# Expert gate and up products of a mixture-of-experts trunk: half of the contraction as three float32r products of split operands

## The chip, the cores and the metric

The kernel runs on one core of one Trainium2 chip. The metric is the device time of one execution in microseconds (us). A profiled execution gives the trace from which all rows below come. The engines are PE (matrix products), ACT (activation functions and copies), DVE (elementwise work), POOL (here it starts the row gathers) and SP (here it starts most DMA transfers). Each works through its own list of instructions in order, and waits on counters (semaphores) that other engines or landed transfers raise.

## The reference

A two-layer trunk over 2048 tokens of width 1024. Each layer has a token mixer (first mLSTM, then dilated attention) and a channel mixer, which is a mixture of 32 experts. Each token picks one group of experts and two experts in it. The part that matters here is the expert itself, run on blocks of 128 token rows of one expert (`MOE_HIDDEN` is 256, `d` is 1024):

```
h = x * (1.0 + sc2) + sh2
...
def run(args):
    xb, e = args
    return (jax.nn.silu(xb @ w_gate[e]) * (xb @ w_up[e])) @ w_down[e]
...
x = layer_norm(ALPHA * x + (1.0 + g2) * y, ln_g[l, 1], ln_b[l, 1])
```

All values are float32.

## The kernel before, in words

The kernel is a chain of phases: projections, mixer, what follows the mixer, and the experts, for each of the two layers. The change lies in the experts phase, function `experts`, with its routing helper `Route`, which sorts the tokens into blocks before the expert loop starts.

After routing, a loop runs over NB = 63 blocks b in each of the two layers, so over 126 blocks. For one block:

- POOL gathers 128 token rows into `xg` (L1502).
- PE turns them (`transposes`, L1522, 8 small products). ACT (L1588, the first four of eight pieces) and DVE (L1644, the other four) scale them into `hT`; each of these steps is called `rows`.
- PE makes the gate and up products (`gate_up`, L1533): eight float32 products over the contraction index k, each 128x128 by 128x512, into one PSUM bank `gu`. They are made in two halves of four, with the turning of the block before (`act_transposes`, L1541) between the halves.
- ACT takes Silu of the gate part (L1610), DVE multiplies with the up part (L1673) into `a`. PE turns `a`; DVE splits the turned `a` into a rounded float32r part and the remainder (`turned`, L1659 and L1661).
- The down weights are split the same way into `wds`: ACT writes the rounded part (`weights_hi`, L1595) and DVE the remainder (`weights_lo`, L1665). PE makes the down product as three float32r products per piece (`down`, L1551, 12 matmuls). DVE weights the result (`output`, L1653), ACT starts its store (`store`, L1604).

The order of one step b on each engine, written out by hand:

- PE: first half of gate/up of b; turning of `a` of b-1; second half of b; turning of the rows of b+1; down product of b-1.
- ACT: Silu of b; a small column copy; rows of b+1; weights_hi of b; store of b-1.
- DVE: turned of b-1; `a` of b; rows of b+1; weights_lo of b; output of b-1.
- SP: gate and up weights of b (2 x 1 MB, ring `wgu` of four blocks); then it waits until weights_lo of b-2 is done, because `wd` has only two buffers; then the down weights of b (1 MB).

The SP list is one queue. It reads:

```
wait_from(sp, gu_ready, b - WB + 1)
...
    sp.dma_start(wgu[:, j, :, n, :], ...).then_inc(gu_in[j], 16)
if not (isinstance(b, int) and b < 2):
    sp.wait_ge(wlo_ready, b - 1)
...
sp.dma_start(wd[:, j % 2, :, :], ...).then_inc(wd_in[j % 2], 16)
```

So the gate and up weights of a block are issued right behind the down weights of the block before it, and both are released by the same weights_lo.

Of the kernel before, what the change touches and what calls it, by code (L numbers as in the profile page):

```python
# [17 lines left out]
P = 128  # L18
# [3 lines left out]
NT = S // P  # L22
KD = D // P
# [1183 lines left out]
class Route:  # L1207

    QN, NV = 4, 4

    def __init__(self, nc, d, ph, lg, ident, wds, y, rank, total, be_row, tok, sums, be):
        self.nc, self.d, self.lg, self.ident, self.tok, self.sums, self.be = nc, d, lg, ident, tok, sums, be
        self.iota_blk, self.mats, self.tok_row = ph.sb("iota", [P, NE + NBP]), ph.sb("mats", [P, 2 * P]), ph.sb("tok_row", [P, NT + P])
        self.iota, self.blk = self.iota_blk[:, 0:NE], self.iota_blk[:, NE:NE + NBP]
# [3 lines left out]
        self.eq = y[:, :, :].rearrange("p a n -> p (a n)").rearrange("p (n b) -> p n b", b=NBP)  # L1218
        self.ohr = ph.sb("ohr", [P, 2 * NT, P], F32R)
        self.rank, self.total = rank, total  # L1220
        self.slot, self.be_row = ph.ps("slot", [P, self.NV, NBP]), be_row
        self.gpad = ph.sb("gpad", [P, NT, 8])
        self.gval, self.gidx = ph.sb("gval", [P, NT, 8]), ph.sb("gidx", [P, NT, 8], U32)
        self.gf, self.pg = ph.sb("gf", [P, NT]), ph.sb("pg", [P, NT])
        self.eg, self.oh4, self.pen = ph.sb("eg", [P, NT, MG]), ph.sb("oh4", [P, NT, MG]), ph.sb("pen", [P, NT, MG])
        self.masked = ph.sb("masked", [P, NT, NE])
        self.val, self.idx = ph.sb("val", [P, NT, 8]), ph.sb("idx", [P, NT, 8], U32)
# [9 lines left out]
        self.dest = ph.sb("dest", [P, NT, NE])  # L1237
        self.destf, self.desti = ph.sb("destf", [P, NT, 2]), ph.sb("desti", [P, NT, 2], I32)
# [184 lines left out]
def experts(nc, d, l, lg):  # L1423
# [4 lines left out]
    with Phase(nc, f"ex{l}") as ph:  # L1428
# [26 lines left out]
        wd_in, stored = ([ph.sem(f"{n}{j}") for j in range(2)] for n in ("wd_in", "stored"))  # L1455
        whi_ready, wlo_ready = ph.sem("whi_ready"), ph.sem("wlo_ready")
        x_in = d["pool_dma"](f"ex{l}")
        route = Route(nc, d, ph, lg, ident, wds, y, acc[0], acc[1], gu[0][0:1, 0, 0:NBP], tok, sums, be)
        views = [d[n][l].rearrange("e (p k) n -> e p k n", p=P) for n in ("moe_w_gate", "moe_w_up", "moe_w_down")]

        with nc.Block() as block:
# [51 lines left out]
            def _(pe):  # L1513
# [63 lines left out]
            def _(act):  # L1577
# [27 lines left out]

                def step(b, j, first, last):
# [12 lines left out]
                step(0, 0, True, False)  # L1619
                with act.Fori(0, (NB - 3) // 2) as i:  # L1620
                    for j in range(2):
                        step(i * 2 + j + 1, (j + 1) % 2, False, False)
                step(NB - 2, 1, False, False)
                step(NB - 1, 0, False, True)
                store(NB - 1, 0)
# [4 lines left out]
            def _(dve):  # L1630
# [51 lines left out]
                with dve.Fori(0, (NB - 3) // 2) as i:
                    for j in range(2):
                        step(i * 2 + j + 1, (j + 1) % 2, False, False)
                step(NB - 2, 1, False, False)
                step(NB - 1, 0, False, True)
                turned(NB - 1)
# [1014 lines left out]
```

## Time and profile before

| what | value |
|---|---|
| median of 3 runs | 4338.2 us (4337.43 to 4338.21) |
| the profiled execution's own time | 4343.49 us |
| its span in the trace | 4341.7 us |
| PE busy | 3820.0 us, 88% of the span |
| DVE busy | 2163.3 us, 50% |
| ACT busy | 1434.4 us, 33% |
| mean data rate over the span | 219 GB/s |

The span is the time from the first to the last recorded instruction. The busy share of an engine is a mean over all phases; what one phase waits for is read in that phase. The expert loops fill about 1236 to 1924 us and 3544 to 4234 us of the span.

### The profile page before, as it was taken

The page shows a single profiled execution, that of the slowest core. Times are in us where ns is not written, and L with a number is a line of the kernel's source. Part 1 is how long each engine was busy: PE and PEld are TensorE (multiplying, and loading weights), DVE is VectorE, ACT ScalarE, POOL GpSimd, SP SyncE. Part 2 cuts the span into 40 slices and gives each one's busy share as a digit, 9 for nine tenths or more (in the row PEclk, how much of TensorE's full clock was granted, in tenths as well). Part 3 has the DMA queues.
Part 4 walks back from the last instruction along what each step waited for, and adds up shares of the span by engine and source line. Part 5 has one row for each costly group of instructions (what it writes and reads, how often), then busy time and mean ns, then how long its engine had stood idle before and what let it go on. Part 6 is the DMA issues. An engine that isn't in the chain of part 4 may idle for free. (4 is left out here: it accounts for less than half of the span.)

```text
span 4341.7 us, 53941 instructions
## 1 busy us (share of the span) xinstructions
PE 3820.0 (88%) x17338; PEld 2823.4 (65%) x17338; DVE 2163.3 (50%) x4777; ACT 1434.4 (33%) x3066; POOL 500.1 (12%) x457
## 2 busy tenths in 40 slices
PE   6999797979779999967998989979996959999990
PEld 3888675868645555546886767868785735555550
DVE  4222313865445555546754333225436845555557
ACT  2222213622233333331212113226574433333334
POOL 0010000000001111114530003321000001111103
PEclk8999897989879999988998999989997969999995
DMA  7343314633179999975547533234355349999988
GB/s 253 126 135 116 127 69 140 197 132 103 56 270 391 389 391 389 390 288 186 180 125 229 170 128 92 72 108 144 119 168 169 129 172 388 392 388 391 388 319 324
DMA packets 651696, 949.09 MB, mean 219 GB/s; under 512 B 31977, under 2 KB 522361, under 8 KB 630309
## 3 DMA queue, kind: packets, MB, share of 16 engines
q1 hardware_dynamic: 596570, 770.89, 51.6%
q0 software_dynamic: 27360, 99.63, 5.9%
q10 hardware_dynamic: 27632, 76.87, 4.5%
q8 instruction: 73, 1.20, 0.1%
q14 instruction: 61, 0.50, 0.0%
HBM read 745.37 MB, written 201.93 MB: 218 GB/s over the span
## 5 line engine op out<-in xcount | busy, mean ns | idle before, releaser
L1533 PE MATMUL ex_gu<-ex_wgu,ex_hT 128*128 128x512 f32 x2016 | 910.7, 595 | 6.9 <-ACT ex_hT L1588 6.9
L1533 PEld LDWEIGHTS ex_gu<-ex_wgu,ex_hT 128*128 128x128 f32 x2016 | 374.8, 191 | 383.8 <-issue 369.5
L1665 DVE TENSOR_TENSOR ex_wds<-ex_wd,ex_wds 128x2048 fp32r<-128x2048 f32 x126 | 288.9, 2293 | 248.2 <-ACT ex_wds L1595 248.2
L1551 PE MATMUL ex_acc<-ex_wds,ex_aT 128*128 128x512 f32 x1512 | 385.7, 404 | 7.7 <-DVE ex_aT L1661 7.7
L2242 PE MATMUL pvo_mm<-pvo_ws,pvo_hT 128*128 128x512 f32 x1536 | 362.0, 395 | 8.7 <-POOL pvo_hT L2393 8.7
L2242 PEld LDWEIGHTS pvo_mm<-pvo_ws,pvo_hT 128*128 128x128 f32 x1536 | 289.1, 190 | 72.9 <-POOL pvo_hT L2393 9.6
L1610 ACT ACTIVATE ex_sg<-ex_gu 128x256 f32<-128x256 f32 x126 | 48.5, 385 | 828.5 <-PE ex_gu L1533 828.5
L1551 PEld LDWEIGHTS ex_acc<-ex_wds,ex_aT 128*128 128x128 f32 x1512 | 278.3, 191 | 65.5 <-DVE ex_aT L1661 8.1
L982 PE MATMUL am_acc<-am_ws,am_yT 128*128 128x512 f32 x1152 | 293.2, 410 | 20.8 <-issue 15.0
L2242 PE MATMUL pq_mm<-pq_ws,pq_hT 128*128 128x512 f32 x1152 | 270.1, 395 | 21.4 <-POOL pq_hT L2393 21.4
L2242 PE MATMUL pv_mm<-pv_ws,pv_hT 128*128 128x512 f32 x1152 | 270.1, 395 | 15.7 <-DVE pv_hT L2366 13.0
L2242 PE MATMUL pk_mm<-pk_ws,pk_hT 128*128 128x512 f32 x1152 | 275.1, 397 | 4.7 <-DVE pk_hT L2366 2.5
L982 PEld LDWEIGHTS am_acc<-am_ws,am_yT 128*128 128x128 f32 x1152 | 219.0, 194 | 71.4 <-issue 22.3
L2242 PEld LDWEIGHTS pv_mm<-pv_ws,pv_hT 128*128 128x128 f32 x1152 | 218.0, 190 | 71.0 <-issue 14.6
L2242 PEld LDWEIGHTS pq_mm<-pq_ws,pq_hT 128*128 128x128 f32 x1152 | 218.1, 191 | 67.7 <-issue 19.0
L2242 PEld LDWEIGHTS pk_mm<-pk_ws,pk_hT 128*128 128x128 f32 x1152 | 217.5, 191 | 50.4 <-DVE pk_hT L2366 2.9
L1595 ACT ACTIVATE ex_wds<-ex_wd 128x2048 fp32r<-128x2048 f32 x126 | 242.7, 1926 | 0.0
L2619 DVE CUSTOM_DVE_ANT_0 at_pr<-at_bs,at_band 128x256 f32<-128x256 f32 (+1 forms) x384 | 117.7, 362 | 213.2 <-PE at_bs L2537 213.0
L1673 DVE TENSOR_TENSOR ex_a<-ex_sg,ex_gu 128x256 f32<-128x256 f32 x126 | 53.0, 421 | 331.3 <-ACT ex_sg L1610 331.3
L1588 ACT ACTIVATE ex_hT<-ex_tp,ex_cols 128x128 f32<-128x128 f32 x504 | 190.2, 459 | 81.7 <-PE ex_tp L1522 81.7
L389 PE MATMUL pqk_mm<-pqk_hT,pqk_ws 128*128 128x512 f32 x768 | 181.3, 398 | 24.4 <-DVE pqk_hT L456 24.4
L2585 ACT ACTIVATE at_pr<-at_pr,at_o 128x256 f32<-128x256 f32 (+1 forms) x384 | 146.9, 451 | 129.8 <-DVE at_o L2619 129.7
(355 smaller groups left out, 5373.7 us busy)
## 6 DMA issues: line engine op xcount, KB each, us to landing
ex_wgu<-in_moe_w_gate_dram SPq DMA_DIRECT2D x126, 1024.0 KB, 8.9
ex_wgu<-in_moe_w_up_dram SPq DMA_DIRECT2D x126, 1024.0 KB, 12.2
ex_wd<-in_moe_w_down_dram SPq DMA_DIRECT2D x126, 1024.0 KB, 6.4
ybuf_scratch<-ex_y ACTq DMA_DIRECT2D x126, 512.0 KB, 6.5
pv_m_w<-in_ada_w_dram SPq DMA_DIRECT2D x16, 1536.0 KB, 7.8
pvo_r_w<-in_ada_w_dram SPq DMA_DIRECT2D x32, 512.0 KB
vo_scratch<-pvo_vo SPq DMA_DIRECT2D x16, 1024.0 KB, 3.9
x_scratch<-am_x SPq DMA_DIRECT2D x32, 512.0 KB, 2.9
```

Of the source, the lines that this page charges most:

```text
L389: ins = nc.tensor.matmul(out_bank, ws[:, b, k, cols], hT[:, j, a, k, :], start=(k == 0 and n == 0), stop=(k == KD - 1 and n == 2))
L982: ins = nc.tensor.matmul(acc[j][half][:, :], yT[:, j, a, k, :], ws[:, b, k, half * CH:(half + 1) * CH], start=(k == 0 and n == 0), stop=(k ...
L1533: ins = nc.tensor.matmul(gu[j][:, :, :], hT[:, j, k, :], wgu[:, jw, k, :, :], start=(k == 0), stop=(k == KD - 1))
L1551: ins = nc.tensor.matmul(acc[half][:, :], aT[:, hi_a, k, :], wds[:, j, hi_w, k, half * CH:(half + 1) * CH], start=(k == 0 and n == 0), sto ...
L1588: ins = nc.scalar.activation(hT[:, j, k, :], tp[0][:, k, :], ACT.Identity, bias=cols[:, 0, k:k + 1], scale=cols[:, 1, k:k + 1])
L1595: nc.scalar.activation(wds[:, j, 0, :, :], wd[:, j, :, :], ACT.Copy).then_inc(whi_ready, 1)
L1610: nc.scalar.activation(sg[:, :], gu[j][:, 0, :], ACT.Silu).then_inc(sg_ready, 1)
L1665: nc.vector.tensor_tensor(wds[:, j, 1, :, :], wd[:, j, :, :], wds[:, j, 0, :, :], ALU.subtract).then_inc(wlo_ready, 1)
L1673: nc.vector.tensor_tensor(a[:, :], sg[:, :], gu[j][:, 1, :], ALU.mult).then_inc(a_ready, 1)
L2242: ins = nc.tensor.matmul(mm[g][:, :], hT[:, j, a, k, :], ws[:, b, k, g * CH:(g + 1) * CH], start=(k == 0 and n == 0), stop=(k == KD - 1 an ...
L2585: nc.scalar.activation(part, part, ACT.Exp, scale=-1.0, bias=o[:, x.par, x.blocks[jb], hh, DH + 1:DH + 2]).then_inc(p_ready, 1)
L2619: nc.vector.tensor_tensor_reduce(out=pr[:, x.n % 2, 2 * hh + jb, 0:n], in0=bs[x.n % 2][hh][:, jb, 0:n], in1=band[:, 2 * P - n:2 * P], scal ...
```

## The change

The contraction index k has eight values. For k = 4 to 7 the products stay float32, on `hT` and `wgu` as they are, and they now come first. For k = 0 to 3 the weights are split into a rounded float32r part `wh` and the remainder `wl`, and the scaled token rows into `hs[:, :, 0]` and `hs[:, :, 1]`; each k then takes three float32r products (rounded by rounded, rounded rows by weight remainder, row remainder by rounded weights). The splits are made by ACT (the rounded parts: `gate_up_hi` for the weights, one more copy in `rows`) and DVE (the remainders: `gate_up_lo`, one more subtraction in `rows`). The weights of block b+2 are split in step b, after the down weights of b. SP's and POOL's lists are unchanged. The loops of ACT and DVE are written out four steps at a time instead of two. To make room, `Route`'s scratch tiles are laid over tiles of the expert loop.

```diff
         wgu = ph.sb("wgu", [P, WB, KD, 2, HID])
+        KR = KD // 2
+        wh, wl = (ph.sb(n, [P, 2, KR, 2, HID], F32R) for n in ("wh", "wl"))
+        hs = ph.sb("hs", [P, 2, 2, KR, P], F32R)
...
                     if half == 0:
-                        pe.wait_ge(hT_act, b + 1)
                         pe.wait_ge(hT_dve, b + 1)
...
-                    for k in range(half * 4, half * 4 + 4):
-                        ins = nc.tensor.matmul(gu[j][:, :, :], hT[:, j, k, :], wgu[:, jw, k, :, :], start=(k == 0), stop=(k == KD - 1))
-                    if half:
+                        for k in range(KR, KD):
+                            nc.tensor.matmul(gu[j][:, :, :], hT[:, j, k, :], wgu[:, jw, k, :, :], start=(k == KR), stop=False)
+                    else:
+                        pe.wait_ge(hlo_ready, b + 1)
+                        pe.wait_ge(glo_ready, b + 1)
+                        for k in range(KR):
+                            low = wl[:, j, k, :, :]
+                            nc.tensor.matmul(gu[j][:, :, :], hs[:, j, 0, k, :], wh[:, j, k, :, :], start=False, stop=False)
+                            nc.tensor.matmul(gu[j][:, :, :], hs[:, j, 0, k, :], low, start=False, stop=False)
+                            ins = nc.tensor.matmul(gu[j][:, :, :], hs[:, j, 1, k, :], wh[:, j, k, :, :], start=False, stop=(k == KR - 1))
...
                     ins.then_inc(hT_act, 1)
+                    act.wait_ge(hT_act, b + 1)
+                    nc.scalar.activation(hs[:, j, 0, :, :], hT[:, j, 0:KR, :], ACT.Copy).then_inc(hhi_ready, 1)
+
+                def gate_up_hi(b, j, jw):
+                    act.wait_ge(gu_in[jw], (32 // WB) * (b - jw) + 32)
+                    nc.scalar.activation(wh[:, j, :, :, :], wgu[:, jw, 0:KR, :, :], ACT.Copy).then_inc(ghi_ready, 1)
...
                     weights_hi(b, j)
+                    if not (isinstance(b, int) and b >= NB - 2):
+                        gate_up_hi(b + 2, j, (jw + 2) % WB)
                     if not first:
                         store(b - 1, 1 - j)
 
+                gate_up_hi(0, 0, 0)
+                gate_up_hi(1, 1, 1)
                 rows(0, 0)
...
                     ins.then_inc(hT_dve, 1)
+                    dve.wait_ge(hhi_ready, b + 1)
+                    nc.vector.tensor_tensor(hs[:, j, 1, :, :], hT[:, j, 0:KR, :], hs[:, j, 0, :, :], ALU.subtract).then_inc(hlo_ready, 1)
+
+                def gate_up_lo(b, j, jw):
+                    dve.wait_ge(ghi_ready, b + 1)
+                    raw = wgu[:, jw, 0:KR, :, :]
+                    nc.vector.tensor_tensor(wl[:, j, :, :, :], raw, wh[:, j, :, :, :], ALU.subtract).then_inc(glo_ready, 1)
...
                     weights_lo(b, j)
                     if not first:
                         output(b - 1, 1 - j)
-
+                    if not (isinstance(b, int) and b >= NB - 2):
+                        gate_up_lo(b + 2, j, (jw + 2) % WB)
```

ACT, one step of the expert loop, before (`ex_sg` is Silu, `ex_hT` the rows of the next block, `ex_wds` weights_hi):

```order
259 L1610 ACTIVATE ex_sg<-ex_gu 128x256
260 L1599 ACTIVATE ex_wcol<-ex_sums 128x1
261 L1588 ACTIVATE ex_hT<-ex_tp,ex_cols 128x128 x4
262 L1595 ACTIVATE ex_wds<-ex_wd 128x2048
263 L1604 DMA ybuf_scratch<-ex_y 128x1024
```

ACT, one step of the same loop now, from the rows of the next block to the following Silu (`ex_hs` is the rounded copy of the rows, `ex_wh` that of the weights of b+2):

```order
282 L1604 ACTIVATE ex_hs<-ex_hT 128x512
283 L1611 REGISTER_ALU
284 L1614 ACTIVATE ex_wds<-ex_wd 128x2048
285 L1608 ACTIVATE ex_wh<-ex_wgu 128x2048
286 L1623 ISA
287 L1623 DMA ybuf_scratch<-ex_y 128x1024
288 L1644 REGISTER_ALU
289 L1644 COMPARE_AND_BRANCH
290 L1630 ACTIVATE ex_sg<-ex_gu 128x256
```

Two copies have come into the step, and the second, of the weights of b+2, stands ahead of the store and of the next Silu.

DVE, one step of the expert loop, before (`ex_aT` is turned, `ex_y` output):

```order
561 L1659 CAST ex_aT<-ex_at 128x256
562 L1661 TENSOR_TENSOR ex_aT<-ex_at,ex_aT 128x256
563 L1673 TENSOR_TENSOR ex_a<-ex_sg,ex_gu 128x256
564 L1644 TENSOR_SCALAR ex_hT<-ex_tp,ex_cols 128x128 x4
565 L1665 TENSOR_TENSOR ex_wds<-ex_wd,ex_wds 128x2048
566 L1653 SCALAR_TENSOR_TENSOR ex_y<-ex_acc,ex_wcol,ex_gain 128x512 x2
567 L1659 CAST ex_aT<-ex_at 128x256
```

DVE, one step now (`ex_hs` is the remainder of the rows, `ex_wl` that of the weights of b+2):

```order
561 L1706 TENSOR_TENSOR ex_a<-ex_sg,ex_gu 128x256
562 L1669 TENSOR_SCALAR ex_hT<-ex_tp,ex_cols 128x128 x4
563 L1672 TENSOR_TENSOR ex_hs<-ex_hT,ex_hs 128x512
564 L1697 TENSOR_TENSOR ex_wds<-ex_wd,ex_wds 128x2048
565 L1685 SCALAR_TENSOR_TENSOR ex_y<-ex_acc,ex_wcol,ex_gain 128x512 x2
566 L1675 REGISTER_ALU
567 L1677 TENSOR_TENSOR ex_wl<-ex_wgu,ex_wh 128x2048
568 L1691 CAST ex_aT<-ex_at 128x256
```

Two subtractions have come into the step, and the one of the weights of b+2 stands between output and the next turned.

## Rows read from the trace of the kernel before

**Rows 1.** Windows: busy us of each engine, granted clock, DMA share, GB/s.

```profile
1302.00:1736.00 434.00, 434.00 (x1530) 258.26 (x1529) 249.53 (x404) 151.52 (x280) 45.80 (x80) 1.00 1.04 390
1736.00:1960.00 224.00, 182.63 (x641) 109.64 (x639) 119.26 (x181) 75.82 (x128) 27.54 (x36) 0.91 0.90 335
```

**Rows 2.** Timeline, one block period: start us, us, engine, line, operation, idle before.

```profile
1501.74 1.05 PE L1522 MATMUL ex_tp<-ex_ident,ex_xg 128*128 128x128 f32 x8
...
1501.94 0.39 ACT L1610 ACTIVATE ex_sg<-ex_gu 128x256 f32<-128x256 f32 x1 [6.56 <-PE ex_gu L1533]
...
1502.52 2.63 PEld L1551 LDWEIGHTS ex_acc<-ex_wds,ex_aT 128*128 128x128 f32 x12
1502.55 3.02 PE L1551 MATMUL ex_acc<-ex_wds,ex_aT 128*128 128x512 f32 x12
1502.83 1.51 ACT L1588 ACTIVATE ex_hT<-ex_tp,ex_cols 128x128 f32<-128x128 f32 x4 [0.41 <-PE ex_tp L1522]
...
1504.22 1.93 ACT L1595 ACTIVATE ex_wds<-ex_wd 128x2048 fp32r<-128x2048 f32 x1
...
1505.42 3.59 PE L1533 MATMUL ex_gu<-ex_wgu,ex_hT 128*128 128x512 f32 x8
...
1506.18 2.29 DVE L1665 TENSOR_TENSOR ex_wds<-ex_wd,ex_wds 128x2048 fp32r<-128x2048 f32 x1 [1.98 <-ACT ex_wds L1595]
...
1508.39 1.40 DVE L1653 SCALAR_TENSOR_TENSOR ex_y<-ex_acc,ex_wcol,ex_gain 128x512 f32<-128x512 f32 x2
...
1509.07 3.60 PE L1533 MATMUL ex_gu<-ex_wgu,ex_hT 128*128 128x512 f32 x8
...
1509.71 0.41 DVE L1659 CAST ex_aT<-ex_at 128x256 fp32r<-128x256 f32 x1
...
1510.20 0.42 DVE L1661 TENSOR_TENSOR ex_aT<-ex_at,ex_aT 128x256 fp32r<-128x256 f32 x1
...
1512.51 1.05 PE L1522 MATMUL ex_tp<-ex_ident,ex_xg 128*128 128x128 f32 x8
```

**Rows 3.** Groups of lines in the whole trace: two operations on 128x512.

```profile
L2366 DVE TENSOR_TENSOR pv_hT<-pv_x,pv_hT 128x512 fp32r<-128x512 f32 x32 | 20.7, 689 | 6.3 <-ACT pv_hT L2283 6.3
...
L2283 ACT ACTIVATE pv_hT<-pv_x 128x512 fp32r<-128x512 f32 x32 | 18.3, 624 | 14.2 <-DMA pv_x<-x2T_scratch 11.1 <-DVE pv_vo L2352 3.1
```

**Rows 4.** Timeline of SP, the transfers issued in the same period.

```profile
1508.63 0.35 SPq L1480 DMA_DIRECT2D ex_wd<-in_moe_w_down_dram  x1
1509.83 0.55 SPq L1476 DMA_DIRECT2D ex_wgu<-in_moe_w_gate_dram  x1
1510.52 1.78 SPq L1476 DMA_DIRECT2D ex_wgu<-in_moe_w_up_dram  x1
```

**Rows 5.** Waits of SP's queue, 1300 to 1750 us: us in total, times, longest.

```profile
SPq L77 <- DVE ex_wds L1665: 322.5, 42, 8.2
```

**Rows 6.** DMA issues of the page: count, KB each, median us to landing.

```profile
ex_wgu<-in_moe_w_up_dram SPq DMA_DIRECT2D x126, 1024.0 KB, 12.2
```

**Rows 7.** Timeline of SP at the loop's start: the first issues, and those after a pause.

```profile
1211.65 0.65 SPq L1476 DMA_DIRECT2D ex_wgu<-in_moe_w_gate_dram  x1
...
1213.10 1.42 SPq L1480 DMA_DIRECT2D ex_wd<-in_moe_w_down_dram  x1
...
1224.05 4.42 SPq L1476 DMA_DIRECT2D ex_wgu<-in_moe_w_up_dram  x1
1250.99 0.34 SPq L1480 DMA_DIRECT2D ex_wd<-in_moe_w_down_dram  x1
...
1252.74 0.61 SPq L1476 DMA_DIRECT2D ex_wgu<-in_moe_w_up_dram  x1
```

**Rows 8.** DMA issues, of 1213.10 and of 1252.74 us: count, KB, us to landing.

```profile
ex_wd<-in_moe_w_down_dram SPq DMA_DIRECT2D x1, 1024.0 KB, 9.4
...
ex_wgu<-in_moe_w_up_dram SPq DMA_DIRECT2D x1, 1024.0 KB, 11.2
```

**Rows 9.** Timeline at the loop's start: the first rows on DVE.

```profile
1234.15 1.36 DVE L1644 TENSOR_SCALAR ex_hT<-ex_tp,ex_cols 128x128 f32<-128x128 f32 x4 [15.68 <-PE ex_tp L1522]
```

More of the change, by code:

```diff
@@ L1218, in __init__ @@
         self.eq = y[:, :, :].rearrange("p a n -> p (a n)").rearrange("p (n b) -> p n b", b=NBP)
-        self.ohr = ph.sb("ohr", [P, 2 * NT, P], F32R)
+        self.ohr = wh[:, :, :, :, :].rearrange("p a k g n -> p (a k g n)").rearrange("p (n r) -> p n r", r=P)
+        spare = xg[:, :, :].rearrange("p a n -> p (a n)").rearrange("p (a c e) -> p a c e", c=NT, e=NE)
         self.rank, self.total = rank, total
         self.slot, self.be_row = ph.ps("slot", [P, self.NV, NBP]), be_row
-        self.gpad = ph.sb("gpad", [P, NT, 8])
-        self.gval, self.gidx = ph.sb("gval", [P, NT, 8]), ph.sb("gidx", [P, NT, 8], U32)
+        early = y[:, 0, :].rearrange("p (a c n) -> p a c n", c=NT, n=8)
+        self.gpad, self.gval, self.val = early[:, 0], early[:, 1], early[:, 2]
+        self.gidx = ph.sb("gidx", [P, NT, 8], U32)
         self.gf, self.pg = ph.sb("gf", [P, NT]), ph.sb("pg", [P, NT])
-        self.eg, self.oh4, self.pen = ph.sb("eg", [P, NT, MG]), ph.sb("oh4", [P, NT, MG]), ph.sb("pen", [P, NT, MG])
-        self.masked = ph.sb("masked", [P, NT, NE])
-        self.val, self.idx = ph.sb("val", [P, NT, 8]), ph.sb("idx", [P, NT, 8], U32)
+        self.eg, self.oh4, self.pen = (y[:, 1, n * NT * MG:(n + 1) * NT * MG].rearrange("p (c g) -> p c g", g=MG) for n in range(3))
+        self.masked = spare[:, 0]
+        self.idx = ph.sb("idx", [P, NT, 8], U32)
         self.ef = ph.sb("ef", [P, NT, 2])
@@ L1230, in __init__ @@
         self.wt = ph.sb("wt", [P, NT, 2])
-        self.oh = [ph.sb(f"oh{j}", [P, NT, NE]) for j in range(2)]
-        self.both = ph.sb("both", [P, NT, NE])
-        self.restart, self.pre = ph.sb("restart", [P, NE, NT]), ph.sb("pre", [P, NE, NT])
+        self.oh = [spare[:, 1 + j] for j in range(2)]
+        self.both = spare[:, 3]
+        more = hT[:, :, :, :].rearrange("p a k t -> p (a k t)").rearrange("p (a n) -> p a n", a=4)
+        self.restart, self.pre = (more[:, i].rearrange("p (e c) -> p e c", c=NT) for i in range(2))
         self.cnti = ph.sb("cnti", [P, NE], I32)
@@ L1456, in experts @@
         whi_ready, wlo_ready = ph.sem("whi_ready"), ph.sem("wlo_ready")
+        ghi_ready, glo_ready, hhi_ready, hlo_ready = (ph.sem(s) for s in ("ghi_ready", "glo_ready", "hhi_ready", "hlo_ready"))
         x_in = d["pool_dma"](f"ex{l}")
-        route = Route(nc, d, ph, lg, ident, wds, y, acc[0], acc[1], gu[0][0:1, 0, 0:NBP], tok, sums, be)
+        route = Route(nc, d, ph, lg, ident, wds, y, wh, xg, hT, sg, a, acc[0], acc[1], gu[0][0:1, 0, 0:NBP], tok, sums, be)
         views = [d[n][l].rearrange("e (p k) n -> e p k n", p=P) for n in ("moe_w_gate", "moe_w_up", "moe_w_down")]
@@ L1604, in store, with step @@
                     act.dma_start(d["ybuf"][ds(b * P, P), :], y[:, j, :]).then_inc(stored[j], 16)
-                def step(b, j, first, last):
+                def step(b, jw, first, last):
+                    j = jw % 2
                     act.wait_ge(gu_ready, b + 1)
@@ L1614, in step @@
                     weights_hi(b, j)
+                    if not (isinstance(b, int) and b >= NB - 2):
+                        gate_up_hi(b + 2, j, (jw + 2) % WB)
                     if not first:
                         store(b - 1, 1 - j)
+                gate_up_hi(0, 0, 0)
+                gate_up_hi(1, 1, 1)
                 rows(0, 0)
                 step(0, 0, True, False)
[L1620 to L1624, printed above, removed]
+                with act.Fori(0, (NB - 3) // WB) as i:
+                    for j in range(WB):
+                        step(i * WB + j + 1, (j + 1) % WB, False, False)
+                for b in range((NB - 3) // WB * WB + 1, NB - 1):
+                    step(b, b % WB, False, False)
+                step(NB - 1, (NB - 1) % WB, False, True)
                 store(NB - 1, 0)
@@ L1665, in weights_lo, with step @@
                     nc.vector.tensor_tensor(wds[:, j, 1, :, :], wd[:, j, :, :], wds[:, j, 0, :, :], ALU.subtract).then_inc(wlo_ready, 1)
-                def step(b, j, first, last):
+                def step(b, jw, first, last):
+                    j = jw % 2
                     if not first:
@@ L1678, in step @@
                         output(b - 1, 1 - j)
+                    if not (isinstance(b, int) and b >= NB - 2):
+                        gate_up_lo(b + 2, j, (jw + 2) % WB)
+                gate_up_lo(0, 0, 0)
+                gate_up_lo(1, 1, 1)
                 rows(0, 0)
                 step(0, 0, True, False)
[L1682 to L1686, printed above, removed]
+                with dve.Fori(0, (NB - 3) // WB) as i:
+                    for j in range(WB):
+                        step(i * WB + j + 1, (j + 1) % WB, False, False)
+                for b in range((NB - 3) // WB * WB + 1, NB - 1):
+                    step(b, b % WB, False, False)
+                step(NB - 1, (NB - 1) % WB, False, True)
                 turned(NB - 1)
```

6 lines of the change are left out of this document (3 added, 3 removed).

## Prediction

> **What bounds the kernel now.** I read first the windows of the expert loop [rows 1]: between 1302 and 1736 us PE is busy 434.00 of 434.00 us at a granted clock of 1.00, with DVE at 249.53 us and ACT at 151.52. So PE bounds this stage, and nothing else in the program is touched. In the same row the transfers run at 390 GB/s with a DMA share of 1.04: they are nearly full as well, and that matters below.
>
> The timeline of one block comes next [rows 2]. The turning of the rows starts at 1501.74 and the next one at 1512.51, so one block takes 10.77 us. It splits into the turning (0.81 us, to 1502.55), the down product (2.87, to 1505.42), the first half of gate/up with the small turning of `a` behind it (3.65, to 1509.07) and the second half (3.44, to 1512.51). Nothing lies between them. ACT and DVE have slack: ACT idles 6.56 us before Silu, DVE 1.98 us before weights_lo.
>
> Last, SP's list. In this period SP issues down weights at 1508.63, gate weights at 1509.83 and up weights at 1510.52 [rows 4], right behind weights_lo, which ends at 1506.18 + 2.29 = 1508.47 [rows 2]; 42 times, for 322.5 us, SP waits for just that [rows 5]. Call the block whose second half of gate/up ends at 1512.51 block n. By the order of SP's list the transfers then issued are the down weights of n+1 and the gate and up weights of n+2. The up weights land 12.2 us later in the median [rows 6], so at 1522.7. PE needs them for the first half of n+2, at 1505.42 + 2 x 10.77 = 1526.96. Today they come 4.2 us early, and no one waits.
>
> **What the change does to PE.** It replaces four float32 products (3.44 us) by twelve float32r products of the same size. The down product's 12 weight loads take 2.63 us [rows 2], 0.22 each, so I take 2.64. PE's own sum falls to 10.77 - 3.44 + 2.64 = 9.97 us. That alone would be worth 0.80 us a block. The four float32 products that stay merely come first.
>
> **What it adds to ACT and DVE, per block.** ACT: a copy of 2048 columns (1.93, the price of weights_hi [rows 2]) and one of 512 (0.62 [rows 3]). DVE: a subtraction over 2048 (2.29 [rows 2]) and one over 512 (0.69 [rows 3]). By the first windows row DVE has 249.53 / 434.00 x 10.77 = 6.2 us of work a block and ACT 3.8; they become 9.2 and 6.3. Both still fit under 9.97 if they never wait. They will wait: this is where the forecast is decided.
>
> **The moved need.** The copy of the weights of n+2 stands in ACT's step n, after weights_hi of n. Silu of n starts at 1512.71 (1501.94 + 10.77). Rows of n+1 start 0.89 us after Silu and take 1.51, their copy 0.62, weights_hi 1.93: ACT reaches the new copy at 1512.71 + 4.95 = 1517.7. The weights land at 1522.7. The need has moved forward by 9 us, from 4.2 us after the landing to 5.0 before it. Behind the waiting copy in ACT's list stand the store and Silu of n+1; behind the subtraction in DVE's list stands turned of n, for which PE's down product waits. Since SP issues transfers only behind weights_lo, and weights_lo comes behind all this, the delay feeds itself: it is a closed loop, and its length sets the period.
>
> **The loop, over three blocks:**
> - end of weights_lo to the issue of the up weights: 1510.52 - 1508.47 = 2.05 [rows 2, 4]
> - landing: L, below
> - copy 1.93, subtraction 2.29, then turned, 1509.71 to 1510.62 = 0.91: together 5.13
> - PE: down 2.87, first half with turning 3.65, second half 2.64 = 9.16; this ends the gate/up product of the block whose weights landed
> - end of product to Silu 0.20, Silu to rows 0.89, rows 1.51, their copy 0.62, weights_hi 1.93, weights_lo 2.29 = 7.44, and SP is released again, now for the weights three blocks on
> - five handovers between engines of 0.04 (weights_hi ends at 1506.15, weights_lo starts at 1506.18): 0.2
>
> Sum: 23.98 + L per three blocks. L has bounds. The median under today's load is 12.2 [rows 6]. After a pause of 27 us in SP's issues (1224.05 to 1250.99 [rows 7]) the same order of down, gate and up met an empty queue, with gathers and stores beside it, and up still took 11.2 [rows 8]. With nothing beside it, the first 3 MB of the loop, issued from 1211.65, were there at 1213.10 + 9.4 = 1222.5, 10.85 us after the first issue [rows 7, 8]; up is issued 1.89 us after down [rows 4], which leaves L = 8.96. I take 11.2: a longer period drains the queue, but gather and store stay. So the period is (23.98 + 11.2) / 3 = 11.7 us, between 10.98 (L = 8.96) and 12.06 (L = 12.2). A shorter loop over two blocks (2.05 + L + 1.93, about 0.5 for store and column copy, then 7.24 from Silu to weights_lo) gives 22.9 / 2 = 11.5, so the longer one decides.
>
> **The sum.** 11.7 - 10.77 = 0.93 us a block. About 60 of the 63 blocks of each layer are under the loop (the first ones start with weights already loaded, the last two copy none): 120 x 0.93 = 112 us. The four new instructions ahead of the loop lie in a wait of 15.68 us for the gathered rows [rows 9]: 1.93 + 3 x 2.29 = 8.8 us at most, nothing if that wait stays; if the weights come late there it is some us, within the range. The scratch tiles laid over others, one wait fewer on PE and the longer written-out loops cost nothing that I can price: they hide in the same wait, or beside PE. The sum against the profiled execution: 4343.5 + 112 = 4455; the median of the runs stands 5.3 us under that execution's 4343.49, so **4450 us**, 2.6% slower. Ends: 120 x 0.21 = 25 gives 4363, 120 x 1.29 = 155 gives 4493. PE would now idle in each block; where it was busy 182.63 of 224.00 us the granted clock was 0.91 [rows 1], and PE's 9.16 us at that clock would add 0.9 / 3 x 120 = 36, so up to 4529.
>
> **Rivals.**
> - *The weights come in time, and the ACT-DVE chain sets the period.* If L were under about 7 us, what remains is a loop over two blocks: 0.20 + 0.89 + 1.51 + 0.62 + 1.93 to weights_lo, 2.29, output 1.32 (start to turned), subtraction 2.29, turned 0.91, PE 9.16, handovers 0.24 = 21.36, so 10.68 a block, 120 x 0.09 = 11 us less: 4327, 0.25% faster. This ends on the other side. For it: 390 GB/s need not be all the queue can carry. Against it: 11.2 us from an empty queue [rows 8]. It decides where 23.98 + L falls to 3 x 10.68, at L = 8.1, below every landing of the up weights that I have a row for. The Trainium skill ("DMA: Bandwidth & Descriptors", section "Where 436 GB/s comes from") sets the ceiling of the fabric at 435 GB/s; by it three megabytes drain in 7.2 us, an estimate from that page, up would land some 5.3 us after its issue, and this rival would hold. The trace speaks against so short a landing.
> - *PE's sum binds.* If ACT and DVE kept ahead of PE, the period would be 9.97 and the time 4338 - 120 x 0.80 = 4242. For it: the busy sums of 9.2 and 6.3 us fit. Against it: both loops above are longer, and DVE needs PE's turned block in every step.
> - *It hardly shows.* Gain on PE and loss in the loop cancel, period within 0.07 us of 10.77. It takes L near 8.4, below the bound from rows.
>
> **How the numbers follow.** The forecast, the loop through the landing of the weights, gets 0.80: the order of the lists leaves no way around it, only L and the clock are open. The chain without weights gets 0.11, and half of it falls within 0.2% (9 us, about what a measurement of this kernel can tell from no change). PE's sum gets 0.04, the cancelling 0.05. So faster 0.10, same 0.10, slower 0.80. The range runs from 4350, just under the loop's lower end, to 4515, near its upper end with a lower clock.
>
> **What would show it.** In the changed profile: a period of 11.0 to 12.1 us between turnings in the loop; ACT idle before the copy of the weights, released by the landing of `ex_wgu`; DVE idle before the subtraction `ex_wl`; PE idle before the down product, released by DVE's `ex_aT`; a data rate of about 360 GB/s; twelve products at 0.22 us. I am wrong if ACT's copy of the weights never waits for a transfer, or if PE stays without gaps.

## The result, and the profile after

The changed kernel takes **4561.9 us** (median of 4 runs, 4558.5 to 4563.8); the kernel before took 4338.2 us beside it. The ratio is 1.0507, with a 95% interval of 1.0495 to 1.0520: slower by 5.1%. The forecast was 4450 us, 2.6% slower, in a range of 4350 to 4515. The direction held; the loss is twice the forecast's.

From the page of the changed kernel, the costliest groups of the expert loop (instruction, count | busy us, mean ns of one | idle us before them, and what ended it):

```profile
L1564 PE MATMUL ex_acc<-ex_wds,ex_aT 128*128 128x512 f32 x1512 | 452.0, 456 | 220.4 <-DVE ex_aT L1693 220.4
...
L1608 ACT ACTIVATE ex_wh<-ex_wgu 128x2048 fp32r<-128x2048 f32 x126 | 241.0, 1912 | 521.5 <-DMA ex_wgu<-in_moe_w_up_dram 521.5
L1677 DVE TENSOR_TENSOR ex_wl<-ex_wgu,ex_wh 128x2048 fp32r<-128x2048 f32 x126 | 288.6, 2291 | 265.6 <-ACT ex_wh L1608 265.1
```

Read them from the second to the third to the first. ACT's new copy of the weights waits 521.5 us in all for the landing of the up weights. DVE's new subtraction then waits 265.1 us for that copy. PE's down product waits 220.4 us for the turned block, which stands behind the subtraction in DVE's list. The first row shows something else as well: 452.0 us of busy time for 1512 products, 66 us more than the 385.7 us that the page of before gives for the same products (L1551, with 7.7 us of idle time before them). The books of PE nearly close with this: 213 us of new idle time and 66 us of slower products, less 126 x 0.61 = 77 us that the float32r products save (3.44 us by [rows 2], 2.83 now), make 202 of the 219 us between the two profiled executions.

The windows of the changed kernel, the whole loop first and then four pieces of 3 us (busy us of PE, PEld, DVE, ACT, POOL; granted clock, DMA share, GB/s):

```profile
1302.00:1736.00 434.00, 371.68 (x1431) 261.76 (x1430) 306.56 (x410) 214.72 (x307) 44.32 (x68) 0.93 0.94 332
1455.00:1458.00 3.00, 0.80 (x8) 0.61 (x6) 0.71 (x1) 2.65 (x5) 1.14 (x2) 1.00 0.99 388
1458.00:1461.00 3.00, 0.43 (x1) 0.43 (x2) 2.83 (x5) 2.97 (x5) 0.00 (x0) 0.89 1.06 401
1461.00:1464.00 3.00, 3.00 (x9) 2.28 (x9) 3.00 (x6) 0.48 (x1) 0.00 (x0) 0.54 1.06 399
1464.00:1467.00 3.00, 3.00 (x10) 1.69 (x9) 2.33 (x3) 1.27 (x1) 0.00 (x0) 1.00 0.56 130
```

The down product in this stretch, from PE's timeline:

```profile
1460.57 4.50 PE L1564 MATMUL ex_acc<-ex_wds,ex_aT 128*128 128x512 f32 x12 [4.77 <-DVE ex_aT L1693]
```

Beside [rows 1], PE has lost 62 of its 434 us, the rate has fallen from 390 to 332 GB/s (the same bytes in longer blocks), and the clock is 0.93 instead of 1.00. The four short windows show where: PE idles for 4.77 us up to 1460.57, the clock falls to 0.54 in the window behind it, that is, to the lower of its two levels, 1.2 GHz, for nearly all of it, and is 1.00 again 3 us later. All of this falls on the down product.

One turn of the loop, from the timelines of SP, ACT, DVE and PE (start, us, engine, line, operation, idle before):

```profile
1480.79 0.73 SPq L1483 DMA_DIRECT2D ex_wgu<-in_moe_w_up_dram  x1
...
1493.04 1.91 ACT L1608 ACTIVATE ex_wh<-ex_wgu 128x2048 fp32r<-128x2048 f32 x1 [6.59 <-DMA ex_wgu<-in_moe_w_up_dram]
...
1494.98 2.29 DVE L1677 TENSOR_TENSOR ex_wl<-ex_wgu,ex_wh 128x2048 fp32r<-128x2048 f32 x1 [4.88 <-ACT ex_wh L1608]
1497.18 0.42 DVE L1691 CAST ex_aT<-ex_at 128x256 fp32r<-128x256 f32 x1
1497.68 0.42 DVE L1693 TENSOR_TENSOR ex_aT<-ex_at,ex_aT 128x256 fp32r<-128x256 f32 x1
...
1498.16 4.49 PE L1564 MATMUL ex_acc<-ex_wds,ex_aT 128*128 128x512 f32 x12 [4.70 <-DVE ex_aT L1693]
1502.49 3.59 PE L1539 MATMUL ex_gu<-ex_wgu,ex_hT 128*128 128x512 f32 x8
...
1508.89 1.05 PE L1529 MATMUL ex_tp<-ex_ident,ex_xg 128*128 128x128 f32 x8
...
1509.09 0.39 ACT L1630 ACTIVATE ex_sg<-ex_gu 128x256 f32<-128x256 f32 x1 [3.11 <-PE ex_gu L1547]
...
1513.98 2.29 DVE L1697 TENSOR_TENSOR ex_wds<-ex_wd,ex_wds 128x2048 fp32r<-128x2048 f32 x1 [1.11 <-ACT ex_wds L1614]
...
1518.95 1.12 SPq L1483 DMA_DIRECT2D ex_wgu<-in_moe_w_up_dram  x1
```

It is the loop of the forecast: landing, copy, subtraction, turned, down product, both halves of gate/up, Silu, weights_lo, the next issue. It takes 38.16 us for three blocks, where the forecast had 35.18 with its L:

| piece | forecast | this turn |
|---|---|---|
| L, issue of the up weights to ACT's copy | 11.2 | 12.25 |
| copy, subtraction, turned | 5.13 | 5.12 |
| down product | 2.87 | 4.33 |
| first half with turning, second half | 6.29 | 6.40 |
| end of product to end of weights_lo | 7.44 | 7.38 |
| to the next issue of the up weights | 2.05 | 2.68 |
| handovers named apart | 0.2 | in the pieces |

Over a longer stretch, Silu starts at 1306.17 and, 39 blocks on, at 1798.55:

```profile
1306.17 0.37 ACT L1630 ACTIVATE ex_sg<-ex_gu 128x256 f32<-128x256 f32 x1
...
1798.55 0.37 ACT L1630 ACTIVATE ex_sg<-ex_gu 128x256 f32<-128x256 f32 x1
```

That is 12.63 us a block, against the forecast's 11.7. With the forecast's own 120 blocks it makes 120 x (12.63 - 10.77) = 223 us; the loss is 224 us by the medians and 219 between the two profiled executions. So the count of blocks was about right, and the miss is in the period.

### The profile page after: what moved, and what is told of

The parts are those of the page before. It is cut to its first block and busy times, and to the rows that moved or that the text cites. A ratio compares the mean times of both kernels' runs of the same rounds, so it can differ in the third digit from the quotient of the medians.

```text
span 4560.4 us, 55275 instructions
## 1 busy us (share of the span) xinstructions
PE 3820.7 (84%) x17842; PEld 2971.3 (65%) x17842; DVE 2515.7 (55%) x5029; ACT 1745.9 (38%) x3318; POOL 527.6 (12%) x457
## 5 line engine op out<-in xcount | busy, mean ns | idle before, releaser
L1564 PE MATMUL ex_acc<-ex_wds,ex_aT 128*128 128x512 f32 x1512 | 452.0, 456 | 220.4 <-DVE ex_aT L1693 220.4
L1564 PEld LDWEIGHTS ex_acc<-ex_wds,ex_aT 128*128 128x128 f32 x1512 | 326.0, 223 | 308.2 <-DVE ex_aT L1693 236.4
L1539 PE MATMUL ex_gu<-ex_wgu,ex_hT 128*128 128x512 f32 x1008 | 457.6, 597 | 11.6 <-DVE ex_hT L1669 11.6
L1608 ACT ACTIVATE ex_wh<-ex_wgu 128x2048 fp32r<-128x2048 f32 x126 | 241.0, 1912 | 521.5 <-DMA ex_wgu<-in_moe_w_up_dram 521.5
L1677 DVE TENSOR_TENSOR ex_wl<-ex_wgu,ex_wh 128x2048 fp32r<-128x2048 f32 x126 | 288.6, 2291 | 265.6 <-ACT ex_wh L1608 265.1
L1539 PEld LDWEIGHTS ex_gu<-ex_wgu,ex_hT 128*128 128x128 f32 x1008 | 193.1, 192 | 206.8 <-issue 187.2
L1545 PE MATMUL ex_gu<-ex_wh,ex_hs 128*128 128x512 f32 x504 | 209.0, 415 | 0.0
```

The lines of the kernel that those rows point to most:

```text
L1545: nc.tensor.matmul(gu[j][:, :, :], hs[:, j, 0, k, :], wh[:, j, k, :, :], start=False, stop=False)
L1564: ins = nc.tensor.matmul(acc[half][:, :], aT[:, hi_a, k, :], wds[:, j, hi_w, k, half * CH:(half + 1) * CH], start=(k == 0 and n == 0), sto ...
L1608: nc.scalar.activation(wh[:, j, :, :, :], wgu[:, jw, 0:KR, :, :], ACT.Copy).then_inc(ghi_ready, 1)
L1677: nc.vector.tensor_tensor(wl[:, j, :, :, :], raw, wh[:, j, :, :, :], ALU.subtract).then_inc(glo_ready, 1)
```

## Experiments

In all of them "the loop's period" is the mean distance of Silu starts between 1300 and 1800 us, and L the mean time from the issue of the up weights to ACT's copy of them, where that copy waited for them. In the changed kernel these are 12.63 and 11.89 us.

### Is it the place of the weights in SP's list?

`e1_gu_ahead` changes SP's list alone: the gate and up weights of b come ahead of the down weights of b-1, so they are issued one block earlier.

```diff
+                def down_weights(b, j):
                     if not (isinstance(b, int) and b < 2):
                         sp.wait_ge(wlo_ready, b - 1)
                         settle(sp, waited)
...
                     for j in range(WB):
                         step(i * WB + j, j)
+                        down_weights(i * WB + (j - 1), (j - 1) % WB)
```

> The changed kernel with SP's list alone reordered: the gate and up weights of a block are issued one block earlier (behind the down weights of two blocks before it, not of the one before it). Theory 'landing' (ACT waits for weights that SP issues too late, and the loop through that landing sets the period): the wait of ACT's weight copy goes from 521 us to under 30, PE's gaps before the down product shrink to about 0.5 us, full clock, and the chain of ACT and DVE without the weights is left: 10.7 us a block, 4326 us, between 4310 and 4350. Rival 'work' (the four new ACT and DVE instructions and their handovers fill the period): no change, 12.5 us a block, over 4500 us. Rival 'clock' (PE at half clock after its gaps is the main price): the gaps behind DVE's order stay, over 4430 us.

Measured: 4319.2 us, ratio to the kernel before 0.9942 [0.9926, 0.9959]; period 10.57 us. Windows and ACT's timeline of this kernel:

```profile
1302.00:1736.00 434.00, 419.48 (x1727) 295.65 (x1727) 365.51 (x493) 255.23 (x370) 47.10 (x82) 1.00 1.05 397
```

```profile
1483.21 1.90 ACT L1619 ACTIVATE ex_wh<-ex_wgu 128x2048 fp32r<-128x2048 f32 x1
1488.50 0.39 ACT L1641 ACTIVATE ex_sg<-ex_gu 128x256 f32<-128x256 f32 x1 [3.40 <-PE ex_gu L1558]
1493.28 1.89 ACT L1619 ACTIVATE ex_wh<-ex_wgu 128x2048 fp32r<-128x2048 f32 x1
1499.55 0.39 ACT L1641 ACTIVATE ex_sg<-ex_gu 128x256 f32<-128x256 f32 x1 [4.38 <-PE ex_gu L1558]
...
1509.61 0.39 ACT L1641 ACTIVATE ex_sg<-ex_gu 128x256 f32<-128x256 f32 x1 [3.40 <-PE ex_gu L1558]
```

The copy has no idle time before it, the clock is back at 1.00, and 243 us are gone by one change of order. What is left is the first rival of the forecast, the chain of ACT and DVE over two blocks: 10.68 us worked out, 10.57 measured; 4327 us forecast for it, 4319 measured. Its steps alternate, 11.05 and 10.06 us from Silu to Silu, as a chain over two blocks does.

`e2_before_gu_ahead` makes the same edit in the kernel before, as a control.

> The kernel before with the same reorder of SP's list. Theory 'landing': there the weights land 4 us before PE needs them, so an earlier issue is worth nothing: within 0.2% of 4338 us (4329 to 4347), 10.77 us a block. Rival: the earlier issue bunches the transfers and makes the down weights late: slower by 0.3% or more. Rival: the reorder is itself a gain, whatever the change does: faster by 0.3% or more.

4342.5 us, ratio 0.9997 [0.9987, 1.0006]: no difference. Where nobody waits for the weights, their order is worth nothing.

`e4_gu_before_down` keeps the release of the changed kernel and only swaps what follows it: gate and up weights first, then the down weights. The diff is against `e1_gu_ahead`.

```diff
-                    wait_from(sp, gu_ready, b - WB + 1)
+                    if not (isinstance(b, int) and b < 3):
+                        sp.wait_ge(wlo_ready, b - 2)
+                        settle(sp, waited)
```

> The changed kernel, where the gate and up weights of a block are released by the same weights_lo as now, but stand in SP's list ahead of the down weights that stood ahead of them. Theory 'landing': the three-block loop loses the issue and the drain of 1 MB (weights_lo to issue of up about 1.5 us for 2.05 to 2.7, landing about 9 us for 12), some 3.5 us in all, so 1.2 us a block and a little more where PE no longer falls to half clock: 11.2 to 11.4 us a block, 4390 to 4420 us. Rival 'work': no change, over 4540 us. Rival 'clock': as 'work', unless PE's gaps vanish.

4486.7 us, 1.0332 [1.0315, 1.0349], period 11.81, L 10.89. The direction is as expected, the size is not: 1 MB fewer ahead of the up weights brings them only 1.0 us sooner. The early release matters more than the place in the queue.

### Is it DVE's order?

`e6_turned_first` leaves SP alone and moves `turned` of b ahead of the subtraction of the weights of b+2, so that the down product no longer stands behind the landing.

```diff
-                    if not first:
-                        turned(b - 1)
-
...
                         output(b - 1, 1 - j)
+                    turned(b)
                     if not (isinstance(b, int) and b >= NB - 2):
                         gate_up_lo(b + 2, j, (jw + 2) % WB)
```

> The changed kernel; on DVE alone `turned` of b is moved ahead of the subtraction of the weights of b+2, SP's list untouched. Loop theory: PE's down product then no longer waits for the landing; the two-block loop over ACT remains (2.05 + L + 1.93 + 0.5 + 7.24 = 11.72 + L over two blocks), with L of 11.2 to 11.9 a period of 11.5 to 11.8 against 12.55, so 4562 - 126 x 0.75 to 1.05 = 4430 to 4470 us, and no half clock ahead of the down product because PE's gap moves. Rival (the landing alone sets the pace, whatever DVE's order): 4562 us, no change.

4475.3 us, 1.0315 [1.0298, 1.0333]; period 11.82 with L 12.22. PE's wait ahead of the down product is gone, and every down product in the stretch is at 3.0 us. PE now waits ahead of the first half of gate/up, for the rows:

```profile
1509.38 3.70 PE L1539 MATMUL ex_gu<-ex_wgu,ex_hT 128*128 128x512 f32 x8 [1.92 <-DVE ex_hT L1669]
```

The two-block loop over ACT remains, as expected: (11.72 + 12.22) / 2 = 11.97 worked out, 11.82 measured, and the time lies 5 us above the expected span because L did not fall. So about two fifths of the loss (87 of 224 us, the slow down products included) hung on the way from the landing over DVE to PE; the other way, over ACT's own list, keeps the rest.

`e3_no_weight_split` takes the splits of the weights out of the loop.

```diff
-                        pe.wait_ge(glo_ready, b + 1)
+                        pe.wait_ge(glo_ready, min(b + 1, 2) if isinstance(b, int) else 2)
...
-                    if not (isinstance(b, int) and b >= NB - 2):
-                        gate_up_hi(b + 2, j, (jw + 2) % WB)
...
-                    if not (isinstance(b, int) and b >= NB - 2):
-                        gate_up_lo(b + 2, j, (jw + 2) % WB)
```

> The changed kernel without the split of the gate and up weights after the first two blocks of each layer (ACT's 1.9 us copy and DVE's 2.3 us subtraction are left out; the products use the split weights of the first two blocks); SP's list as in the changed kernel. Theory 'landing': ACT no longer waits for weights, and either PE's own sum is left (10.07 us a block, the shortest step seen in e5; 4250 us) or the transfers at their best rate so far of 404 GB/s (10.4 us a block, 4290 us). Which of the two it is tells what bounds e5. Rival 'work of the small splits' (copies of the rows and their handovers also set the period): over 4400 us.

4292.6 us, 0.9886 [0.9866, 0.9905]; period 10.38 at 404 GB/s and a DMA share of 1.05. All of the loss hangs on the two instructions that split the weights. Without them the loop is still not at PE's own sum; it stops at a rate of 404 GB/s, which comes back below.

### What does the lower clock cost?

The down product at 4.33 us instead of 2.87 is 1.46 us in a turn of three blocks. To tell that price from the rest, small float32 products without use were put into PE's gap, first 12 of them.

```diff
                     if not first:
+                        for _ in range(12):
+                            nc.tensor.matmul(route.slot[:, 0:2, :], ident[:, :], ident[:, :], start=True, stop=True)
                         down(b - 1, 1 - j)
```

> The changed kernel, and on PE twelve small 128x128 products more in every block, ahead of the down product; nothing reads their result. Theory 'clock in the loop' (behind a gap of some 4.7 us one down product in three runs at half clock, 4.3 us for 2.9, inside the loop over three blocks): the fillers take 1.2 us a block out of that gap, PE stays at full clock, the loop loses about 1.4 us per three blocks: more work and yet faster by 40 to 60 us, 4500 to 4520 us, granted clock of the loop up from 0.93 to 0.98 or more. Rival (the clock falls beside the loop, not in it): same time, or slower by up to 126 x 1.2 = 150 us where PE's own sum counts.

4585.1 us, 1.0559 [1.0542, 1.0577]: a miss, and one of the experiment. The 12 products took 2.6 us in every block, more than twice what I had priced, so PE was busy for 434.00 of 434.00 us and its own sum, 12.74 us, became the period. This says nothing about the clock. So 4 and 8 products were tried.

> The changed kernel with 4 small float32 products without use (0.22 us each by the run with 12, so 0.87 us a block, PE's own sum 10.94) in PE's gap ahead of the down product. If the half clock behind that gap is what lengthens the loop by 1.46 us per three blocks, and PE's shorter gap (about 3.9 instead of 4.7 us) keeps the clock up: a period of about 12.06, 4500 us, and down products of 3.0 us behind a gap. If the clock falls behind the shorter gap as well: 4562 within 10 us and down products of 4.3 to 4.5 still there.

With 4: 4537.2 us, 1.0454 [1.0436, 1.0471]; period 12.34 in the mean. Within this one run, the loop goes in two ways. From PE's timeline, down products:

```profile
1405.02 3.04 PE L1564 MATMUL ex_acc<-ex_wds,ex_aT 128*128 128x512 f32 x12 [1.44 <-DVE ex_aT L1695]
1416.01 2.99 PE L1564 MATMUL ex_acc<-ex_wds,ex_aT 128*128 128x512 f32 x12
...
1476.92 3.01 PE L1564 MATMUL ex_acc<-ex_wds,ex_aT 128*128 128x512 f32 x12 [0.56 <-DVE ex_aT L1695]
1490.05 4.61 PE L1564 MATMUL ex_acc<-ex_wds,ex_aT 128*128 128x512 f32 x12 [1.91 <-DVE ex_aT L1695]
...
1527.80 4.61 PE L1564 MATMUL ex_acc<-ex_wds,ex_aT 128*128 128x512 f32 x12 [2.25 <-DVE ex_aT L1695]
...
1752.58 4.61 PE L1564 MATMUL ex_acc<-ex_wds,ex_aT 128*128 128x512 f32 x12 [3.05 <-DVE ex_aT L1695]
```

From 1405.02 to 1476.92 no down product is slow, and six blocks take 71.90 us, 11.98 each. From 1490.05 to 1752.58 each third one takes 4.6 us, and 21 blocks take 262.53 us, 12.50 each. The difference, 0.52 a block or 1.56 in three, is the price of one slow product, 1.6 us.

> The same with 8 products: 1.73 us a block, PE's own sum 11.80, gap about 3 us. Theory of the half clock: a period of about 12.06, 4500 us, granted clock 1.00 in the loop. Rival (the loop is set by landings alone, and the clock costs nothing): 4562 us with the clock at 1.00.

With 8: 4524.1 us, 1.0423 [1.0406, 1.0440], no down product above 3.06 us between 1300 and 1800 us, windows:

```profile
1302.00:1736.00 434.00, 425.59 (x2060) 318.96 (x2059) 311.28 (x421) 223.94 (x320) 63.31 (x71) 1.00 0.99 341
```

So 38 us came back with the clock at 1.00, where some 60 were expected. The period is 12.27 and L has risen to 12.36 us; with that L and the turn's other pieces (with 2.87 for the down product, 2.21 us to the issue) the loop gives (12.36 + 5.12 + 2.87 + 6.40 + 7.38 + 2.21) / 3 = 12.11; the 0.16 us a block beyond that is not accounted for. The longer landing alone takes back (12.36 - 11.89) / 3 x 120 = 19 us of what the clock gave. The loop is still bound by the landing: ACT waits 161.0 us for it between 1400 and 1800 us.

### What sets the landing?

`e8_half_down_weights` loads half of the down weights:

```diff
-                    sp.dma_start(wd[:, j % 2, :, :], ...
+                    m = JH if isinstance(b, int) and b < WB else 1
+                    sp.dma_start(wd[:, j % 2, 0:m, :], ...
```

> The changed kernel, where from the fifth block of each layer on only half of the down weights are loaded (512 KB of 1 MB); the products use what the buffer held. Theory 'landing': the up weights stand behind them in the queue and land 1.3 us sooner (512 KB at 390 GB/s), so the three-block loop loses 1.3 us and some half clock: 0.4 to 0.6 us a block, 50 to 75 us faster, 4490 to 4510 us. Rival 'work' (ACT and DVE work sets the period): within 0.3% of 4562 us.

4547.1 us, 1.0472 [1.0451, 1.0493]; L 11.80, hardly below 11.89. A miss. The windows of this kernel:

```profile
1302.00:1736.00 434.00, 382.41 (x1474) 268.29 (x1473) 313.68 (x421) 221.34 (x316) 56.05 (x70) 0.94 0.88 297
```

The rate has fallen with the bytes, from 332 to 297 GB/s, so the bytes that are left came hardly sooner. Why the rate fell was not tried.

`e12_pieces_only` lays the gate and up weights apart in SBUF, so that a partition receives 8 KB in a row instead of eight pieces of 1 KB (likewise `wh`, `wl` and their readers):

```diff
-        wgu = ph.sb("wgu", [P, WB, KD, 2, HID])
+        wgu = ph.sb("wgu", [P, WB, 2, KD, HID])
...
-                        sp.dma_start(wgu[:, j, :, n, :], ...
+                        sp.dma_start(wgu[:, j, n, :, :], ...
```

> The changed kernel with gate and up weights laid out apart in SBUF, so that a transfer writes 8 KB in a row per partition instead of eight pieces of 1 KB; every list of instructions as it is. If the short pieces make the landing long: L falls from 11.9 by 1 to 2.5 us, the period to 11.7 to 12.2 and the time to 4455 to 4520 us. Rival (L is set by what is queued ahead and beside, whatever the pieces): L at 11.9, 4562 us.

4549.8 us, 1.0467 [1.0442, 1.0491]; L 11.54.

> The changed kernel with whole 8 KB pieces and only half of the down weights loaded after the first four blocks (the down product works on what was there, part of the computation is left out). If the landing is the bytes queued ahead and beside, at the rate of long pieces: L falls from 11.5 by 0.5 MB at 417 GB/s, 1.3 us, to about 10.3, the period to about 12.0 and the time to about 4490 us. Rival (the landing is not set by bytes ahead of it): L stays at 11.3 to 11.8, 4535 to 4550 us.

Both at once: 4527.3 us, 1.0421 [1.0402, 1.0439]; L 11.13. So the landing gets shorter by 0.1, 0.35 and 0.8 us in the three runs, each time by less than expected. What sets the rest of it stays open.

### A version that beats both

`e5_gu_ahead_turned_first` puts the edits of `e1_gu_ahead` and `e6_turned_first` together.

> The changed kernel with SP's list as in e1_gu_ahead, and in DVE's list the splitting of the turned activations (turned) put ahead of the subtraction of the weights of b+2. Theory 'landing', and behind it the chain of ACT and DVE: with the weights early, PE's down product no longer waits for that 2.29 us subtraction, and PE's own sum is left, 10.0 to 10.3 us a block (by e1's row for the float32r half), 4240 to 4290 us, faster than the kernel before by 1 to 2%; if the transfers cannot pass 400 GB/s, 10.5 us a block and 4305 us. Rival 'work': over 4500 us.

4293.5 us, 0.9886 [0.9869, 0.9902]; period 10.36. From its waits between 1400 and 1800 us, and its windows:

```profile
ACT ex_wh L1619 <- DMA ex_wgu<-in_moe_w_up_dram: 108.8, 39, 4.0
```

```profile
1302.00:1736.00 434.00, 425.42 (x1761) 298.78 (x1761) 372.82 (x504) 262.72 (x377) 70.82 (x84) 1.00 1.05 404
```

With the chain of ACT and DVE opened, the copy waits for its weights in each block again, now at 404 GB/s and a share of 1.05: the same stop as in `e3_no_weight_split`, so here the transfers themselves bind. `e9_whole_pieces` adds the layout of `e12_pieces_only`.

> e5_gu_ahead_turned_first with the ring of gate and up weights laid out so that each transfer writes 8 KB in one piece to a partition (as the down weights do) and not eight pieces of 1 KB. In e5 ACT waits for weights again, at 404 GB/s and with SP hardly waiting. Theory 'the small pieces limit the transfers': the rate rises, ACT's wait for weights goes under 20 us, and PE's own sum is left: 10.07 us a block, 4250 us (4240 to 4265). Rival 'the total rate is the limit': 404 GB/s stays, 4285 to 4295 us as e5.

**4258.4 us**, 0.9808 [0.9791, 0.9824]: faster than either kernel. Windows, and PE's down products:

```profile
1302.00:1736.00 434.00, 434.00 (x1812) 307.77 (x1811) 382.50 (x518) 267.57 (x388) 62.18 (x86) 1.00 1.01 417
```

```profile
1487.64 3.00 PE L1575 MATMUL ex_acc<-ex_wds,ex_aT 128*128 128x512 f32 x12
1490.48 3.59 PE L1550 MATMUL ex_gu<-ex_wgu,ex_hT 128*128 128x512 f32 x8
...
1497.69 3.00 PE L1575 MATMUL ex_acc<-ex_wds,ex_aT 128*128 128x512 f32 x12
```

PE is busy throughout, no wait for the weights is left, and the period, 10.07 us (1487.64 to 1497.69), is PE's own sum: the change's gain of 0.70 us a block in full. 417 GB/s is what this pace needs, and the long pieces carry it. Two controls show which edit does what.

> The kernel before with gate and up weights laid out apart in SBUF (8 KB in a row per partition and transfer), nothing else. PE is busy throughout its loop there, so the layout buys nothing: within 0.3% of 4338 us. Rival (the float32 products or the transfers gain from the layout by themselves, and the best version's gain is not the float32r products'): faster by 1% or more.

4344.1 us, 1.0002 [0.9993, 1.0012]: the layout alone gives the kernel before nothing.

> The changed kernel with two of the three edits of the best version: gate and up weights issued one block ahead of the down weights, and whole 8 KB pieces; DVE's order as in the change. If the chain of ACT and DVE over two blocks (10.68 us by the sum) binds here as it did with 1 KB pieces: 10.5 to 10.7 us a block, 4310 to 4330 us, so that the third edit is needed. Rival (the transfers bound that run): 10.1 to 10.3 us a block, 4260 to 4285 us.

4320.6 us, 0.9950 [0.9934, 0.9967], period 10.56: as `e1_gu_ahead`, to 1.4 us. The layout is worth 35 us only where the transfers bind, behind the other two edits. Behind the earlier issue, both other edits are needed, each for the bound that the one before it uncovers; the two of them without the earlier issue were not run.

## Why the prediction was half right

**What bounds the kernel, and where the change cuts** was right. PE was full [rows 1], the weights came 4.2 us before their need, and the change moved the need ahead of the landing. All waits that the forecast named are there, in its order (ACT for the landing, DVE for ACT, PE for DVE), and `e1_gu_ahead` removes the first two by moving the issue and cuts the third from 53.6 to 13.7 us (1400 to 1800 us).

**The closed loop over three blocks** was right in its path, and in three of its pieces to 0.11 us. The period came out 12.63 instead of 11.7, which is all of the miss: 120 x 0.93 = 112 us, from 4450 to 4562. The step that failed is the sizing of two terms of the sum, both too small:

- *PE 9.16 us, taken at the full clock.* I saw that a gap would lower the clock, priced it at 36 us from the 0.91 of [rows 1], and put it at the upper end instead of into the sum. It belonged in the sum: the forecast itself says that PE would idle in each block. Its size was too small too, because a mean clock over a stretch spreads over all products what falls, here, on the one product behind the gap, which lies on the loop. By `e10_filler_4` it is 0.52 us a block where it occurs, 62 us over 120 blocks; by the page 66 us; what comes back without it is 38 us, with a landing that is 0.47 us longer.
- *L = 11.2 us.* I took the row after a pause [rows 8] over the median under load [rows 6], reasoning that a longer period drains the queue. The rate did fall, to 332 GB/s, but the landing stayed at 11.89, near the 12.2 of [rows 6]. (11.89 - 11.2) / 3 x 120 = 28 us. `e8_half_down_weights` and `e15_half_down_pieces` show how little a lighter queue gives.

The two make 94 us of the 112 by the page's 66, and the issue of the up weights 2.22 us behind weights_lo instead of 2.05 adds 7. What is left over comes from taking means: 11.89 is the mean of L over all blocks, but the slow product stands in each third block, and so on one of three interleaved turns of the loop. On that turn alone (13 of them, with copies from 1342 to 1797 us) the mean L is 12.11, the down product 4.54, the way to the next issue 2.25, and all other pieces 18.99 instead of 19.06. That is 0.91 + 1.67 + 0.20 - 0.07 = 2.71 us above the forecast's 35.18, and 40 turns of it make 108 of the 112 us; the rest is the rounding of 11.73 to 11.7. Of the 108, the slow product has 67 and the landing 36.

Of the signs, the period (12.63 us, not 11.0 to 12.1) and the rate (332 GB/s, not about 360) missed by the same step, since the rate is the bytes of a block over its period. The range failed by the same step: 12.2 for L and the lower clock together, both in the text, gave 4529 as an end, and I closed the range at 4515. Even 4529 is short of the 4562 measured.

**PE's own sum** was given as 9.97 us and is 10.07 [`e9_whole_pieces`]. I had priced twelve float32r products at their weight loads, 2.64 us; the second half takes 2.83 (12 products 0.23 us apart, and a slower first one behind float32). The better row was the down product's own 2.87 [rows 2].

**The rivals.** The first, weights in time, did not hold: the landing was far from the 8.1 us at which it decides. As a mechanism it is confirmed, to 0.11 us a block, once the weights are issued earlier. The Trainium skill ("DMA: Bandwidth & Descriptors", "Where 436 GB/s comes from") gives a ceiling of 435 GB/s; the best stretch here is at 417. That such a rate can be sustained says little of how long one transfer among five takes: the landing is 11.89 us at 332 GB/s and 12.3 in the median of `e9_whole_pieces` at 417, where nobody waits for it.

## What to carry to other kernels

When a change makes an instruction need a transfer earlier, compare its new place with the issue of that transfer, not with today's slack, and move the issue in the same change; here one block earlier in SP's list was worth 243 us. Price a loop that will leave PE idle with its products at the lower clock right behind the gap, on the path, and take landings as they are under load. After each bound removed, read the next one. Alone, the order of issue was worth 243 us, the order on DVE 87 and the length of the pieces 12; one behind the other they gave 243, 26 and 35 us, 304 together.

## What the runs showed that I had not expected

- The clock's fall is not a matter of the length of the last gap alone: with 4 products in the gap, down products take 4.61 us behind idle times of 1.91 to 3.05 us, but 3.04 behind 2.07 (at 1392.33); in `e4_gu_before_down` one behind 3.00 us of idle time (at 1564.90) takes 3.02, others behind 2.5 us take 4.6 (rows below). What decides was not tried. The Trainium skill ("TensorE: Matmul & The Clock Gate", "What's actually happening") has the monitor's window run free of the program, by which equal gaps may end differently; these rows agree with that, without showing it. From PE's timelines, the first row of `e10_filler_4`, the others of `e4_gu_before_down`:

```profile
1392.33 3.04 PE L1564 MATMUL ex_acc<-ex_wds,ex_aT 128*128 128x512 f32 x12 [2.07 <-DVE ex_aT L1695]
...
1528.93 4.59 PE L1577 MATMUL ex_acc<-ex_wds,ex_aT 128*128 128x512 f32 x12 [2.54 <-DVE ex_aT L1706]
...
1564.90 3.02 PE L1577 MATMUL ex_acc<-ex_wds,ex_aT 128*128 128x512 f32 x12 [3.00 <-DVE ex_aT L1706]
```

- The landing of the up weights hardly follows the bytes in the queue: 11.80 us with half of the down weights left out, against 11.89, while the rate of the loop fell from 332 to 297 GB/s.
- A small float32 128x128 product costs 0.22 us of PE's time in `e7_filler`: each stands in the trace as two matmuls of 0.11 us (12 products, 24 matmuls, 2.6 us).
